# A chunked recurrence moved from 128x128 masked blocks to 64x64 blocks on four quadrants of TensorE

## The diff under test

- The matrices are kept as 64x64 blocks, eight on each half of the partitions. Each product of two such blocks is issued with 64 rows and 64 columns of TensorE, in turn on the four quadrants (`QUADS`: half of the head pair, half of the chunk pair). The masked off-diagonal chunks are no longer computed.
- `a`, `r`, `b`, `k` with their decays stay in pairs of heads on 128 partitions, so that VectorE writes each in one instruction of 1024 columns, and the decays are an exponential of running sums in place of a running product; one of the two reciprocals goes.
- A is computed twice (A1, A, one transposed). Kk and Rk come from one product KR of 128 columns. U and W, before one product UW, are two.
- X and the transpose share a bank (XT); a block is transposed by a product with the identity. The inversion works in two halves of the blocks.
- In Y the parts that need no state come first, the merge halves between, the state parts last. The sums of the output norm stand between the products of the first branch. The five merge products stay behind the key sums.

```diff
 def inverse_jobs():
     jobs = []
     for n in LEVELS:
-        jobs += [("X", n, b) for b in range(4)]
-        jobs += [("TT", n, b) for b in range(4) if n > 2]
-        jobs += [("MX", n, b) for b in range(4)]
+        jobs += [("XT", n, t, c) for t in range(TT) for c in range(2)]
+        jobs += [("MX", n, t, e) for t in range(TT) for e in range(2)]
...
-            do(eng.reciprocal(chunks(Di), dnow))
...
-                for j in range(4):
-                    o = {w: til[w][:, 2 * j + hh, :].rearrange("p (c n) -> p c n", n=CH) for w in "abkr"}
...
-                    do(stt(o["a"], at(kkn), -1.0, ch(dprev)[:, j], ALU.mult, ALU.mult), s["tilde_done"])
-                    do(tt(o["b"], at(aa), at(Di), ALU.mult), s["tilde_done"])
-                    do(tt(o["k"], at(k_), at(Di), ALU.mult), s["tilde_done"])
-                    do(tt(o["r"], at(r_), ch(dnow)[:, j], ALU.mult), s["tilde_done"])
...
+            do(tt(til["k"], k_, Di, ALU.mult), s["tilde_done"])
+            do(tt(chunks(til["r"]), chunks(r_), dnow, ALU.mult), s["tilde_done"])
...
+            do(stt(chunks(til["a"]), chunks(kkn), -1.0, dprev, ALU.mult, ALU.mult), s["tilde_done"])
...
+            do(tt(til["b"], aa, Di, ALU.mult), s["tilde_done"])
...
+            HALF = (slice(0, CH), slice(CH, P))
+            QUADS = [(hh, e, hh ^ e) for e in range(2) for hh in range(2)]
...
-            for w, left, right in (("A", "a", "b"), ("Kk", "k", "a"), ("Rb", "b", "r"),
-                                   ("Rk", "k", "r")):
...
+            for w, left, right in (("A1", "a", "b"), ("A", "a", "b"), ("KR", "k", None), ("Rb", "b", "r")):
...
             for n in LEVELS:
-                for b in range(4):
-                    use(("X", n, b))
-                    taken(pe, ("MX", n // 2, b) if n > 2 else ("M1", b))
-                    for h in range(4):
-                        last = mm(B(("X", n, b))[:, h * P:(h + 1) * P], Am[:, 4 * b + h, :], Mm[:, 4 * b + h, :])
-                    fill(last, ("X", n, b))
-                for b in range(4) if n > 2 else ():
-                    use(("TT", n, b))
-                    for h in range(4):
-                        last = turn(B(("TT", n, b))[:, h * P:(h + 1) * P], Mm[:, 4 * b + h, :])
-                    fill(last, ("TT", n, b))
-                for b in range(4):
-                    use(("MX", n, b))
...
-                    for h in range(4):
-                        last = mm(B(("MX", n, b))[:, h * P:(h + 1) * P], Tm[:, 4 * b + h, :],
-                                  Xm[:, b, h * P:(h + 1) * P])
-                    fill(last, ("MX", n, b))
+                for t in range(TT):
+                    jobs = [("XT", n, t, c) for c in range(2)]
+                    pairs(*jobs)
+                    for e in range(2):
+                        taken(pe, ("MX", n // 2, t, e) if n > 2 else ("M1", e))
+                    last = {}
+                    for j in range(4):
+                        for hh, e, c in QUADS:
+                            mm(at(e, jobs[c], j * CH), Am[HALF[c], hh, 4 * t + j, :], Mm[HALF[c], e, 4 * t + j, :])
+                    for j in range(4):
+                        for hh, e, c in QUADS:
+                            last[c] = turn_at(at(e, jobs[c], (4 + j) * CH), Mm[HALF[c], e, 4 * t + j, :], HALF[c])
+                    filled_both((last[0], last[1]), jobs)
+                for t in range(TT):
+                    jobs = [("MX", n, t, e) for e in range(2)]
+                    pairs(*jobs)
+                    for c in range(2):
+                        taken(pe, ("XT", n, t, c))
+                    last = {}
+                    for j in range(4):
+                        for hh, e, c in QUADS:
+                            last[e] = mm(at(c, jobs[e], j * CH), XT[HALF[e], 2 * t + c, 1, j * CH:(j + 1) * CH],
+                                         XT[HALF[e], 2 * t + c, 0, j * CH:(j + 1) * CH])
+                    filled_both((last[0], last[1]), jobs)
...
+                    if n == BRANCHES[0] and ct == 2:
+                        for e in range(2):
+                            taken(pe, ("Y", e))
+                        head_sums("mean", yb)
+                    if n == BRANCHES[0] and ct == 6:
+                        pe.wait_ge(s["y_sq"], 1)
+                        head_sums("var", yq)
```

More of the change, by code:

```diff
@@ L95, in shape_constants @@
     for n in (1, 2, 4, 8, 16, 32):
-        off = (i // (2 * n) == j // (2 * n)) & (i // n % 2 == 0) & (j // n % 2 == 1)
+        off = (ci // (2 * n) == cj // (2 * n)) & (ci // n % 2 == 0) & (cj // n % 2 == 1)
         if n == 1:
-            put("lo1", off.T * 1.0)
+            put("lo1", np.tile(off[0:CH].T, (2, 1)) * 1.0)
         else:
@@ L201 @@
              ("rank",): 7, ("count",): 5, ("gateT",): 4}
+LATE_BANK |= {job: n % 6 for n, job in enumerate(inverse_jobs())}
 BANK, _used = {}, [0] * NB
@@ L320, in build @@
         cw2, pe_sb = A.take(2, DH), A.take(2, 16)
+        nwt = A.take(12, DH)
         hT = A.take(KD, S)
@@ L896, in _, with blocks @@
[L896 to L903, removed]
+            def blocks(job, n=8):
+                return B(job)[:, 0:n * CH].rearrange("p (a n) -> p a n", a=n)
@@ new lines, in _ @@
+            for hh in range(2):
+                full(("A1", hh))
+                free(eng.copy_predicated(T1[:, hh], bc(C("lo1"), 1, 8).bitcast(U32), blocks(("A1", hh))), ("A1", hh))
+            for hh in range(2):
+                full(("A", hh))
+                free(tt(Am[:, hh], blocks(("A", hh)), bc(C("low"), 1, 8), ALU.mult), ("A", hh))
+            o = CONST["upp"][0]
+            both = const[:, o:o + 2 * CH]
+            for hh in range(2):
+                for t in range(TT):
+                    full(("KR", hh, t))
+                    free(tt(KR[:, hh, 4 * t:4 * t + 4].rearrange("p a w n -> p a (w n)"),
+                            B(("KR", hh, t)).rearrange("p (a n) -> p a n", a=4), bc(both, 1, 4), ALU.mult),
+                         ("KR", hh, t))
@@ new lines, in _ @@
+            for hh in range(2):
+                full(("Rb", hh))
+                free(tt(Rb[:, hh], blocks(("Rb", hh)), bc(C("uppi"), 1, 8), ALU.mult), ("Rb", hh))
+            for n in LEVELS:
+                for t in range(TT):
+                    for e in range(2):
+                        full(("MX", n, t, e))
+                        free(eng.copy_predicated(Mm[:, e, 4 * t:4 * t + 4], bc(C(f"up{n}"), 1, 4).bitcast(U32),
+                                                 blocks(("MX", n, t, e), 4)), ("MX", n, t, e))
@@ L904, in _ @@
             for c in (1, 2):
[L905 to L908, removed]
+                do(tt(Qs[:, c], Qs[:, c], Ss[:, c - 1], ALU.add))
                 settle()
-                do(tt(stmp, stmp, Ss[:, c - 1], ALU.add))
+                for hh in range(2):
+                    lanes = slice(DH * hh, DH * hh + DH)
+                    job = ("state", c, hh)
+                    full(job)
+                    free(tt(stmp[lanes], psum[lanes, BANK[job][0], 0:4 * DH].rearrange("p (j n) -> p j n", j=4),
+                            Qs[lanes, c], ALU.add), job)
+                    settle()
@@ L920, in _, with gated @@
             do(tt(yq, yb, yb, ALU.mult), s["y_sq"])
+            def gated(n, ct):
+                job = ("branch", n, ct)
+                full(job)
+                taken(eng, ("merge", n * KD + ct))
+                b = B(job).rearrange("p (j s) -> p j s", j=2)
+                g2 = tg[:, n * KD + ct:n * KD + ct + 2, :]
+                if n == 0:
+                    free(stt(mixT[:, ct:ct + 2, :], g2, 1.0, b, ALU.add, ALU.mult), job)
+                else:
+                    prod = mprod[:, ct // 2 % 2, :].rearrange("p (j s) -> p j s", j=2)
+                    free(stt(prod, g2, 1.0, b, ALU.add, ALU.mult), job)
+                    settle()
+                    do(tt(mixT[:, ct:ct + 2, :], mixT[:, ct:ct + 2, :], prod, ALU.add), s["mix_done"])
+            for ct in range(0, KD, 2):
+                gated(BRANCHES[0], ct)
             taken(eng, ("var", 1))
@@ L1207, in _ @@
                 free(cp(gg[:, 2 * q:2 * q + 2, :], halves(("up", "g", q))), ("up", "g", q))
+            eng.wait_ge(s["sums_done"], 1)
+            do(act_(Di.rearrange("p j (c n) -> p (j c) n", n=CH), sums[:, :, 1:CH + 1], ACT.Exp, scale=-1.0), s["D_ready"])
+            do(act_(Dc, sums, ACT.Exp), s["D_ready"])
             for q in range(2):
                 full(("ksum", q))
-                free(act_(Di[:, 2 * q:2 * q + 2, :], halves(("ksum", q)), ACT.Sqrt), ("ksum", q))
+                free(act_(norm[:, 2 * q:2 * q + 2, :], halves(("ksum", q)), ACT.Sqrt), ("ksum", q))
             for ct in MERGES["ksum"]:
@@ L1236, in _ @@
[L1236 to L1242 removed]
+                free(cp(tok["v"][:, t].rearrange("p j n -> p (j n)"), B(("vtok", t))), ("vtok", t))
@@ new lines, in copied @@
+            def copied(dst, job):
+                full(job)
```

(164 more changed lines are left out.)

336 lines of the change are left out of this document (118 added, 218 removed).

## The computation

```python
def step(state, inp):
    r_t, w_t, k_t, v_t, a_t, b_t = inp
    sa = jnp.einsum('bhvk,bhk->bhv', state, a_t)
    state = (state * w_t[:, :, None, :] + sa[..., None] * b_t[:, :, None, :]
             + v_t[..., None] * k_t[:, :, None, :])
    return state, jnp.einsum('bhvk,bhk->bhv', state, r_t)
...
y = ((y - mu) * lax.rsqrt(var + GN_EPS)).reshape(B, S, H * N) * ln_w + ln_b
bonus = jnp.sum(r4 * k4 * r_k, axis=-1, keepdims=True) * v4
y = (y + bonus.reshape(B, S, H * N)) * g
```

```python
branches = jnp.einsum('nbsc,ncd->bsnd', jnp.stack([o_a, o_b, o_m], axis=0), w_branch[l])
gates = jax.nn.sigmoid((merge_logits + b_merge[l]).astype(jnp.float32)).reshape(B, S, N_BRANCHES, D)
mixed = jnp.sum(gates.astype(branches.dtype) * branches, axis=2)
x = x + mixed @ w_out[l]
```

## The kernel as it stood

| | us |
|---|---|
| median of 3 runs | 1428.06 |
| lowest and highest | 1424.24, 1431.78 |
| profiled execution | 1423.79 |
| its span | 1422.0 |
| TensorE busy | 1344.4 (95%) |
| VectorE busy | 431.4 (30%) |
| ScalarE busy | 179.4 (13%) |
| granted clock, mean | 0.978 |

### Its profile

One profiled execution on the slowest core, in us unless ns is written; L12 is line 12 of the kernel. 1 busy time (PEld: TensorE's weight loads), 2 busy tenths in 40 slices (PEclk: granted clock), 3 DMA queues, 4 the chain that ended last, 5 costly groups with the idle time before them and its releaser, 6 DMA issues.

```text
span 1422.0 us, 16995 instructions
## 1 busy us (share of the span) xinstructions
PE 1344.4 (95%) x6800; PEld 709.4 (50%) x6800; DVE 431.4 (30%) x1009; ACT 179.4 (13%) x411; POOL 13.3 (1%) x13
## 2 busy tenths in 40 slices
PE   6999999899999999999999999988999899999897
PEld 3568888699978544343343333432434334434332
DVE  3422453683235232221221212221122212213122
ACT  0002333414310010000000000000000000000000
POOL 0100000000000000000000000000000000000000
PEclk9998999999999999999999999999999999999999
DMA  7442232130017799999999999999999999999997
GB/s 309 162 163 90 69 117 111 60 118 1 1 75 318 311 393 407 426 427 427 428 426 428 427 427 428 427 428 428 427 428 428 428 428 427 427 427 428 428 427 301
DMA packets 33633, 456.36 MB, mean 321 GB/s; under 512 B 4126, under 2 KB 4510, under 8 KB 6078
## 3 DMA queue, kind: packets, MB, share of 16 engines
q1 hardware_dynamic: 33598, 455.87, 76.8%
HBM read 454.80 MB, written 1.05 MB: 321 GB/s over the span
## 4 chain that ended last, share of the span: by engine, by line
PE 75%; DMA 22%; DVE 2%; issue 1%; ACT 0%; SPq 0%; POOL 0%; DVEq 0%; POOLq 0%
PE banks L1306 71%; DMA arena<-experts 21%; PE banks L1309 4%; DVE arena L1017 1%; DMA arena<-weights 1%; DMA arena<-x 0%; DVE arena L732 0%; DVE arena L821 0%; SPq L478 0%; DVE arena L628 0%; ACT arena L1160 0%; DVE arena L609 0%; ACT arena L1171 0%; DVE arena L823 0%; ACT arena L1196 0%
## 5 line engine op out<-in xcount | busy, mean ns | idle before, releaser
L1306 PE MATMUL banks<-arena 128*64 128x512 f32 (+11 forms) x6152 | 1269.8, 484 | 59.8 <-DMA arena<-experts 39.4
L1306 PEld LDWEIGHTS banks<-arena 128*64 128x64 f32 (+4 forms) x6152 | 641.2, 163 | 623.9 <-issue 589.0
L1088 DVE COPY arena<-banks 128x512 f32<-128x512 f32 x32 | 22.1, 692 | 367.6 <-PE banks L1306 367.6
L1309 PEld LDWEIGHTS banks<-arena 128*128 128x128 f32 (+3 forms) x648 | 70.5, 140 | 83.6 <-issue 80.3
L1309 PE MATMUL banks<-arena 128*128 128x128 f32 (+3 forms) x648 | 96.6, 280 | 13.5 <-DVE arena L622 10.0
L1054 DVE TENSOR_TENSOR arena<-banks,arena 128x512 f32<-128x512 f32 x64 | 44.1, 689 | 209.3 <-PE banks L1309 209.3
L1283 ACT ACTIVATE arena<-arena 128x256 f32<-128x256 f32 x64 | 26.7, 416 | 572.3 <-DVE arena L1058 572.3
L1281 ACT COPY arena<-banks 128x512 f32<-128x512 f32 x64 | 37.5, 585 | 267.4 <-PE banks L1306 267.4
L1017 DVE TENSOR_TENSOR arena<-banks,arena 128x512 f32<-128x512 f32 x32 | 22.1, 692 | 96.1 <-PE banks L1306 96.1
L1062 DVE SCALAR_TENSOR_TENSOR arena<-arena 128x256 f32<-128x256 f32 x64 | 27.3, 426 | 17.9 <-ACT arena L1283 17.9
L1160 ACT ACTIVATE arena<-arena 128x256 f32<-128x256 f32 (+2 forms) x56 | 22.9, 411 | 40.8 <-DVE arena L754 40.8
(11 more groups left out here) (168 smaller groups left out, 291.9 us busy)
## 6 DMA issues: line engine op xcount, KB each, us to landing
arena<-experts SPq DMA_DIRECT2D x192, 2048.0 KB, 24.5
arena<-weights SPq DMA_DIRECT2D x22, 2048.0 KB, 7.8
arena<-const SPq DMA_DIRECT2D x1, 1166.5 KB, 11.3
arena<-x SPq DMA_DIRECT2D x2, 512.0 KB, 3.9
arena<-mem SPq DMA_DIRECT2D x1, 1024.0 KB, 13.4
arena<-x SPq DMA_DIRECT2D x1, 1024.0 KB, 17.3
out<-arena SPq DMA_DIRECT2D x2, 512.0 KB, 2.9
arena<-up SPq DMA_DIRECT2D x2, 256.0 KB, 17.4
```

The costliest lines, as they stand in the source:

```text
L1088: eng.tensor_copy(osb, psum[:, 7, :]).then_inc(s["bank7_out"], 1)
L1306: return pe.matmul(o, lhsT, rhs, start=start, stop=stop, skip_group_check=True)
L1309: return pe.transpose(o, in_, ident[0:in_.shape[0], 0:in_.shape[0]])
```

## Forecast, written ahead of the run

The bound was a two-part chain: TensorE's work ahead of the experts, then their weight loads at 418 GB/s. The recurrence's 42 us and 1 us from ahead of it made 43 us less: 1386 us, range 1368 to 1412.

## Timing with the edit

The edit saved 2.5% of the run time.

The changed kernel takes 1391.24 us (median, 1385.17 to 1394.42) beside 1426.15 us of the kernel before in the same measurement: ratio 0.9745, 95% interval 0.9698 to 0.9792. That is 34.9 us less. The spans of the two profiled executions, 1388.2 and 1422.0 us, differ by 33.8 us.

The account below looks back on a forecast made before the run.

Parts of the forecast that it names:

- the expert stage would pass the gain on: Expert weight loads, from 480 us: they start when the first part frees space, so TensorE's earlier savings come off in full.
- VectorE's savings are hidden: Merge products, 263.97 to about 304.9 us: TensorE stays busy beside VectorE's copies, so VectorE forms give only about 1 us.
- one after another the small products would give no gain: Recurrence, rival: no quadrant overlap, 0.053 us per instruction, waits on top, about 1436 us; chance of slower 0.05.
- The size of the recurrence: Recurrence, 304.9 to 410 us: twofold overlap, 0.026 us per instruction; some 56 us in place of 98, 42 less.
- the waits: Recurrence, between levels, where ScalarE needs four 0.58 us copies: a few us beside 50 for products and 3 for transposes.
- the better case: Recurrence: fourfold quadrant overlap with copies as the limit would give 55 us; no chance of its own stated.
- The time behind the recurrence: Behind the recurrence, where first-branch products now cover the norm's sums: stays as it is within a microsecond.

## Afterwards

### Why the prediction came out as it did

**The main cause.** The changed kernel is 34.9 us faster because the 64x64 products of its recurrence, issued on the four quadrants of TensorE in turn, overlap. With the same instructions issued in runs of 8 on one quadrant it took 1409.1 us, in runs of up to 16 it took 1434.6 us (27.4 us of these at half clock), against 1391.2 us turn by turn and 1426.2 us before. At the full clock the stretch from the gate (merge) products, which stand ahead of the recurrence in TensorE's list, to the end of the triangular matrices' inversion takes 67.6 us before, 70.0 in the longest runs, 59.2 in runs of 8; in the changed kernel it takes 46.3. With the rest of the change in place and without the overlap, no gain is left.

**That the expert stage would pass the gain on: right.** It was said that the first part's saving comes off the end in full. 34.8 us were saved at the first product of the layer's output projection (464.3 before, 429.5 after), 33.8 at the end of the span.

**That VectorE's savings are hidden: right.** The last decayed copy ends 17 us earlier, beside a TensorE that is full of gate products until 303.0 us. About 1 us was forecast from there and 1.7 came, but the size is luck: 0.6 us are an earlier start of the gate products, and 1.0 is the same 168 products taking 39.9 us in place of 40.9 at a mean clock of 0.96 in place of 0.94.

**That one after another the small products would give no gain: right, the number by luck.** This rival had 0.053 us per instruction, 102 us for the recurrence and 1436 us in all. With the longest runs on a quadrant the kernel took 1434.6 us. But an instruction on one quadrant alone needs 57 to 60 ns. In that run one took 0.045 us in the inversion, as some overlap was left, and 27.4 us at half clock made up for it.

**The size of the recurrence: the step that failed.** The prediction took 0.026 us per small instruction (a twofold overlap), 50 us for 1,940 of them, 3 for whole transposes and a few for waits: 56 in place of 98. The recurrence took 67.0 in place of 98.2, so the saving was 31.2 us and not 42. The term that was mis-sized is the waits. From 303 us to behind the recurrence TensorE's small products and its transposes show (shape, count, busy us and mean ns, then idle time before them):

```profile
L1319 PE MATMUL banks<-arena 64*64 64x64 f32 x1872 | 42.9, 238 | 17.3 <-issue 12.1 <-ACT arena L1228 2.8 <-DVE arena L891 2.3
...
L1319 PE MATMUL banks<-arena 64*64 64x128 f32 x64 | 3.3, 376 | 0.0
L1322 PE MATMUL banks<-arena 128*128 128x128 f32 x24 | 3.0, 274 | 0.0
```

The 1,936 small instructions were busy for 46.2 us where 50 were counted, and the transposes for 3.0. The waits were 17.3 us in place of a few. Together these are 66.5 of the 67.0 us. The overlap itself was underrated: at the full clock four start within 60 ns, 0.015 us each, where one quadrant alone needs 57 to 60 ns each. But TensorE doesn't get its instructions at that pace. In the five levels of the inversion they come at 0.029 us per pair of weight load and matmul, a 16 KB instruction packet every 3.4 to 4.1 us. TensorE stands idle until 1.3 to 1.5 us after one has landed, for 10.7 of the 12.1 us without a visible cause in the whole recurrence. The copies account for another 5.1. Three runs show that the number of instructions sets the pace of the inversion. With 320 pairs more, each of one column, its levels took 41.6 us in place of 29.9. With twice the columns in 112 of the 192 pairs of a level they took 29.0. With 64 pairs fewer per level and as many columns they took 22.9. The clock has a part in the last two numbers: over four levels at the full clock they are 23.0 and 17.9 beside 22.5.

By stretch, counted at 0.026 us per small instruction and 3 us for the transposes, the recurrence was over by 1.8 us ahead of the levels, 4.9 in them and 7.0 behind them, 13.7 in sum, of which some 3 had been allowed for waits. The excess behind the levels isn't only supply. The part of the output Y that needs the state puts its 48 instructions on one quadrant at a time, 58 ns each, 2.8 us where 1.25 were counted. And the granted clock was half the full one for some 7 us there. It was so for some 7 us in the levels as well, and for some 3 us ahead of them (mean clock 0.90 from 303.0 to 319.4). The rows of the changed kernel show it (stretch, length, busy times, then the clock):

```profile
336.30:343.00 6.70, 5.07 (x252) 4.76 (x252) 1.44 (x4) 2.05 (x4) 0.00 (x0) 0.89 0.02 5
343.00:350.00 7.00, 4.63 (x146) 3.93 (x143) 1.55 (x4) 2.15 (x4) 0.00 (x0) 0.62 0.01 2
350.00:355.00 5.00, 3.38 (x192) 3.05 (x191) 0.04 (x1) 2.15 (x4) 0.00 (x0) 1.00 0.03 7
355.00:361.00 6.00, 5.36 (x130) 4.99 (x131) 1.67 (x3) 1.35 (x4) 0.00 (x0) 0.52 0.01 3
361.00:376.00 15.00, 13.48 (x204) 11.37 (x203) 6.98 (x11) 0.90 (x3) 0.00 (x0) 0.97 0.01 2
```

The fifth level, at half clock for most of its length, took 7.4 us beside 5.6 for each of the others. So of the 4.9 us in the levels about 1.8 are the clock and about 3 the supply and the copies. Behind the levels, the shares of supply, clock and the single quadrant weren't measured apart.

**The limit named for the better case: wrong for this kernel.** The better case, 55 us less, had fourfold overlap and the copies as the limit. The overlap did come, but the copies were not the limit: in the levels the waits for them are 3.7 us, those without a visible cause 5.9. Only with a third of the instruction pairs taken out of each level are the waits for ScalarE's copies the largest, 2.6 us.

**The time behind the recurrence: right within about a microsecond.** A 1.8 us wait for the last branch's weights went, and 1.0 us was lost from the output products on, 1 us less in all.

### What to carry to other kernels

Issue small products on the quadrants turn by turn: here the same list in runs of 8 lost half of the gain, in runs of up to 16 all of it. Once they overlap, count instructions and not columns: over the inversion TensorE got a pair of weight load and matmul every 0.029 us here, though its quadrants could start one every 0.015. At the full clock, over four levels of the inversion, wider products cost 0.5 us while a third fewer gained 4.6. And look what TensorE's list holds when another engine's chain gets shorter: 17 us of VectorE gave nothing that can be seen, beside gate products that stayed in place.

### What the runs showed of the hardware that was not expected

- Instruction supply as a limit: packets of 16 KB every 3.4 to 4.1 us in the inversion of the changed kernel, never two within 3.2 us in any kernel traced, and TensorE idle until 1.3 to 1.5 us after one landed. While it worked at 0.2 us per instruction on the gate products, two packets lay 27.7 us apart (starts at 280.66 and 308.37), with none between them. The first gap behind them was the longest, 2.1 us from 308.56 on.
- Runs on one quadrant overlap with their neighbours by more than one instruction: of eight, three start 2 to 7 ns behind the one before.
- The granted clock fell to half (1.2 of 2.4 GHz) within the recurrence in the changed kernel and all its variants, and never there in the kernel before. A long idle time ahead of it isn't needed: with the instructions in runs of 8, and in runs of up to 16, on one quadrant, TensorE had been busy for 58 of 59 and 69 of 70 us at the full clock, and then had half of it for 27 us each. It had stood for 1.2 and 1.0 us shortly before the fall. Whether that short stop or the kind of work makes the clock fall was not found.
